# A fourth row buffer in the convolution with later weight copies, a mask as a minimum after the exponential, and three buffers for overflow weights

## The diff under test

The zero row that fills xs first is no tile of its own any more: it is the fourth of four row buffers. The weight copies of the convolution begin at step 16 and go at 32 in 54 steps (before: step 10, 32 in 60). The mask is no matmul: after the exponential VectorE takes the minimum with 0 or 3e38. In the expert stages overflow weights have three buffers, overflow rows four (five before), the rows beyond 128 one (two before); an expert's load is issued as soon as its buffer is free (before, loads from wcat were held until after the next overflow block), and overflow blocks begin one expert later.

```diff
--- before.py
+++ after.py
@@ -400,19 +400,6 @@
                 tr.dma("pool", "wAo", wload(w_out, w_out_d, wB2))
                 for k in range(2, OWN // TW):
                     load_xt(k)
-                zrow = sb(st_, "zrow", [128, D], BF16)
-                zB = Buf("zrow")
-                es32 = zrow[:, :].bitcast(F32)
-                tr.dma("sp", "sink", [(es32[32 * g:32 * g + 1, :], sinkrow_d[g:g + 1, :], (), [zB]) for g in range(4)])
-
-                def SINKS():
-                    for g in range(4):
-                        tr.op("act", lambda e: e.activation(out=esrow[32 * g:32 * g + 1, :], in_=es32[32 * g:32 * g + 1, :], func=AF.Exp),
-                              reads=[zB], writes=[esB])
-                    tr.op("dve", lambda e: e.memset(zrow[:], 0.0), writes=[zB])
-                    tr.dma("pool", "zero", [(xs[0:32 * CAP, :].rearrange("(a p) d -> p a d", p=128),
-                                           zrow[:].bitcast(U16).unsqueeze(1).to_broadcast([128, 32 * CAP // 128, D]), [zB], xsB)])
-
                 ns = norm_scratch(st_)
                 xn = [sb(st_, "xnA%d" % i, [128, NCH, TW], BF16) for i in range(2)]
                 xnB = [parts("xnA%d" % i) for i in range(2)]
@@ -427,7 +414,19 @@
                 y = [sb(st_, "y%d" % i, [128, NCH, TW], BF16) for i in range(2)]
                 yB = [parts("y%d" % i) for i in range(2)]
                 tr.op("dve", lambda e: e.memset(u[:, :, 0:2], 0.0), writes=uB)
-                S = dispatch_setup(st_, 0, L0_MOE_TILES, 1, ns=norm_scratch(st_, NCH), nxr=3)
+                S = dispatch_setup(st_, 0, L0_MOE_TILES, 1, ns=norm_scratch(st_, NCH))
+                zrow, zB = S["xr"][3], S["xrB"][3]
+                es32 = zrow[:, :].bitcast(F32)
+                tr.dma("sp", "sink", [(es32[32 * g:32 * g + 1, :], sinkrow_d[g:g + 1, :], (), [zB]) for g in range(4)])
+
+                def SINKS():
+                    for g in range(4):
+                        tr.op("act", lambda e: e.activation(out=esrow[32 * g:32 * g + 1, :], in_=es32[32 * g:32 * g + 1, :], func=AF.Exp),
+                              reads=[zB], writes=[esB])
+                    tr.op("dve", lambda e: e.memset(zrow[:], 0.0), writes=[zB])
+                    tr.dma("pool", "zero", [(xs[0:32 * CAP, :].rearrange("(a p) d -> p a d", p=128),
+                                           zrow[:].bitcast(U16).unsqueeze(1).to_broadcast([128, 32 * CAP // 128, D]), [zB], xsB)])
+
                 psA = {"ss": 6}
                 tiles = L0_CONV_TILES
                 NT = len(tiles)
@@ -536,8 +535,8 @@
                         f_()
                     for _, f_ in sorted([f for f in todo if isinstance(f, tuple)], key=lambda f: -f[0]):
                         f_()
-                    if k < len(seq) and k >= 10:
-                        stage_upto(0, (k - 9) * 32 // 60)
+                    if k < len(seq) and k >= 16:
+                        stage_upto(0, (k - 15) * 32 // 54)
                     if k == len(seq) - 1:
                         for e in range(3):
                             load_w(0, e)
@@ -791,25 +790,25 @@
             with ExitStack() as st_:
                 NB = sum(n // 128 for (_, n) in tiles)
                 T2 = CAP - 128
-                NW, NXO, NXT = 3, 5, 5
+                NW, NXO, NXT, NWO = 3, 4, 5, 3
                 J = NOV[l]
                 w = [arena[:, i, :] for i in range(NW)]
                 wB = [slotB(i) for i in range(NW)]
-                wo1 = sb(st_, "wov", [128, 6144], BF16)
-                wo = [wo1[:, :], arena[:, 3, :]]
-                woB = [[Buf("wov")], slotB(3)]
+                wo1 = [sb(st_, "wov%d" % i, [128, 6144], BF16) for i in range(2)]
+                wo = [wo1[0][:, :], arena[:, 3, :], wo1[1][:, :]]
+                woB = [[Buf("wov0")], slotB(3), [Buf("wov1")]]
                 xo = [sb(st_, "xo%d" % i, [128, D], BF16) for i in range(NXO)]
                 xoB = [Buf("xo%d" % i) for i in range(NXO)]
                 for i in range(NXO):
                     tr.op("pool", lambda e: e.memset(xo[i][:], 0.0), writes=[xoB[i]])
-                for i in range(2):
+                for i in range(NWO):
                     tr.op("pool", lambda e: e.memset(wo[i], 0.0), writes=woB[i])
                 O = {"rx": o_rx[l], "rw": o_rw[l], "B": ovB[l]}
                 with ExitStack() as s2:
                     xg = [sb(s2, "xg%d" % i, [128, D], BF16) for i in range(3)]
                     xgB = [Buf("xg%d" % i) for i in range(3)]
-                    xh = [sb(s2, "xh%d" % i, [128, D], BF16) for i in range(2)]
-                    xhB = [Buf("xh%d" % i) for i in range(2)]
+                    xh = [sb(s2, "xh", [128, D], BF16)]
+                    xhB = [Buf("xh")]
                     xT = [sb(s2, "xT%d" % i, [128, NCH, CAP], BF16) for i in range(NXT)]
                     xTB = [parts("xT%d" % i, 2) for i in range(NXT)]
                     xU = [sb(s2, "xU%d" % i, [128, NCH, 128], BF16) for i in range(3)]
@@ -820,7 +819,8 @@
                     hdB = [Buf("hd%d" % i) for i in range(2)]
                     ym = [sb(s2, "ym%d" % i, [128, D], F32) for i in range(2)]
                     ymB = [Buf("ym%d" % i) for i in range(2)]
-                    yh = [sb(s2, "yh%d" % i, [T2, D], F32) for i in range(2)]
+                    yh_ = sb(s2, "yh", [2 * T2, D], F32)
+                    yh = [yh_[T2 * i:T2 * i + T2, :] for i in range(2)]
                     yhB = [Buf("yh%d" % i) for i in range(2)]
                     yo = [sb(s2, "yo%d" % i, [128, D], F32) for i in range(2)]
                     yoB = [Buf("yo%d" % i) for i in range(2)]
@@ -829,7 +829,7 @@
                     def load_x(e):
                         p = e % 3
                         if e % 4 == 0:
-                            g, q = e // 4, (e // 4) % 2
+                            g, q = e // 4, 0
                             tr.dma("sp", "xh%d" % q, [(xh[q][:].bitcast(U16), xs[4096 + g * 128:4096 + (g + 1) * 128, :], xsB, [xhB[q]])])
                         tr.dma("sp", "xg%d" % p, [(xg[p][:].bitcast(U16), xs[e * 128:(e + 1) * 128, :], xsB, [xgB[p]])])
 
@@ -838,7 +838,7 @@
                         tr.idma("xo%d" % p, [(xo[p][:].bitcast(U16), O["rx"][:, ovcol[j]:ovcol[j] + 1], xs[:], False, NSLOT - 1, xsB + [O["B"]], [xoB[p]])])
 
                     def load_wo(j):
-                        p = j % 2
+                        p = j % NWO
                         tr.idma("wo%d" % p, [(wo[p], O["rw"][:, ovcol[j]:ovcol[j] + 1], wcat_d[l][:], False, NE * 128 - 1, [O["B"]], woB[p])])
 
                     for e in range(3):
@@ -849,7 +849,7 @@
                     ovcol = [i // 2 + (half if i % 2 else 0) for i in range(J)]
                     for e in range(NE):
                         seq.append(("m", e))
-                        want = -(-(e - 1) * J // (NE - 2)) if e > 1 else 0
+                        want = -(-(e - 2) * J // (NE - 3)) if e > 2 else 0
                         while done < min(want, J):
                             seq.append(("o", done))
                             done += 1
@@ -858,7 +858,7 @@
                         kind, i = seq[k]
                         if kind == "m":
                             return i, CAP, w[i % NW], wB[i % NW], xT[i % NXT], xTB[i % NXT]
-                        return i, 128, wo[i % 2], woB[i % 2], xU[i % 3], xUB[i % 3]
+                        return i, 128, wo[i % NWO], woB[i % NWO], xU[i % 3], xUB[i % 3]
 
                     def turn(src, sB):
                         b = nxt[0] % 2
@@ -886,7 +886,7 @@
                             return
                         if i % 4 == 0:
                             g = i // 4
-                            b, pv = turn(xh[g % 2], xhB[g % 2])
+                            b, pv = turn(xh[0], xhB[0])
                             for r in range(4):
                                 s = (i + r) % NXT
                                 take("act" if r % 2 else "dve", xT[s][:, :, 128:CAP], pv[:, :, 32 * r:32 * r + 32], xTB[s][1], b)
@@ -930,23 +930,18 @@
                         p = i % 2
                         if kind == "m":
                             tr.op("dve", lambda e: e.tensor_copy(out=ym[p][:], in_=y2(4, 128)), reads=[PB[4], PB[5]], writes=[ymB[p]])
-                            tr.op("act", lambda e: e.activation(out=yh[p][:], in_=y2(6, T2), func=AF.Copy),
+                            tr.op("act", lambda e: e.activation(out=yh[p], in_=y2(6, T2), func=AF.Copy),
                                   reads=[PB[6], PB[7]], writes=[yhB[p]])
                             tr.dma("sp", "ym%d" % p, [(ys[i * 128:(i + 1) * 128, :], ym[p][:].bitcast(I32), [ymB[p]], [ynew()])])
-                            tr.dma("sp", "yh%d" % p, [(ys[4096 + i * T2:4096 + (i + 1) * T2, :], yh[p][:].bitcast(I32), [yhB[p]],
+                            tr.dma("sp", "yh%d" % p, [(ys[4096 + i * T2:4096 + (i + 1) * T2, :], yh[p].bitcast(I32), [yhB[p]],
```

(34 more changed lines are left out.)

## The program it belongs to

```python
h = concat(meta_tokens, x)                                   # D_MODEL = 1024
b, c, v = split(rms_norm(h) @ w_in); u = c * v               # layer 0: convolution of width 3
h = h + (b * (u[t-2] * cw[0] + u[t-1] * cw[1] + u[t] * cw[2])) @ w_out
h = h + moe(rms_norm(h))                                     # 32 experts in 4 groups, 2 for each token
k, v = split(rms_norm(h) @ w_kv); k = rope(k)                # 4 key/value heads
q = rope(rms_norm(h) @ w_q)                                  # layer 1: 16 heads of 64
s = q . k / 8, only where 0 <= qpos - kpos < 128, else -1e30
p = softmax(concat(s, sink))[..., :-1]
h = h + (p @ v) @ w_o
h = h + moe(rms_norm(h))
out = rms_norm(h)                                            # meta tokens dropped
# moe: the best of 4 groups, in it the best 2 of 8 experts;
#      out += weight_e * ((silu(t @ w_gate[e]) * (t @ w_up[e])) @ w_down[e])
```

## Baseline

| | before |
|---|---|
| time, median of 3 runs (lowest to highest) | 1888.91 us (1885.78 to 1893.54) |
| profiled execution, its own time / span of the slowest core | 1888.96 us / 1887.9 us |
| spans of the 8 cores | 1857.4 to 1887.9 us |
| busy: PE, DVE, ACT, POOL | 1374.8, 784.3, 806.6, 556.0 us |
| convolution with its dispatch | about 0 to 441 us |
| expert stage of layer 0 | about 441 to 876 us |
| attention with the combination of layer 0 | about 876 to 1442 us |
| expert stage of layer 1 | about 1442 to 1795 us |
| final combination and norm | about 1795 to 1888 us |
| weight copies wst<-wcat | 76 of 768 KB, 18.8 us from issue to landing |
| 128x1024 on DVE in attention (L1159, float32) | 1.28 to 1.31 us each |

### One profiled run, no edit

The page is one execution under the profiler, slowest core; times in us unless marked ns, Lnnn a source line. Parts: engine busy times, 40 slices in busy tenths (PEclk is TensorE's granted clock), DMA queues, the critical chain, the costliest instruction groups (busy, mean ns, idle before and its releaser), DMA issues.

```text
span 1887.9 us, 34378 instructions; the slowest of 8 cores (1857.4 to 1887.9 us)
## 1 busy us (share of the span) xinstructions
PE 1374.8 (73%) x11371; PEld 969.8 (51%) x11467; DVE 784.3 (42%) x2116; ACT 806.6 (43%) x1592; POOL 556.0 (29%) x596
## 2 busy tenths in 40 slices
PE   3899299953487586773589888889853688788744
PEld 2787277732366465652335444454332566666533
DVE  2667177763122132221334555555452223232267
ACT  2454155431133233332476667566631234343354
POOL 4001111215132232322544333423214333232270
PEclk8999699976788798886788889889875899898965
DMA  9999987953989789687999545753683698889687
GB/s 166 263 222 113 129 116 110 161 112 110 201 208 218 192 212 238 151 216 176 168 144 152 114 86 105 137 90 73 91 156 123 167 263 213 273 225 278 181 282 253
DMA packets 104966, 325.18 MB, mean 172 GB/s; under 512 B 35009, under 2 KB 45633, under 8 KB 95960
## 3 DMA queue, kind: packets, MB, share of 16 engines
q0 software_dynamic: 63968, 191.22, 57.1%
q1 hardware_dynamic: 40824, 131.75, 20.1%
HBM read 574.05 MB, written 171.44 MB: 395 GB/s over the span
## 4 chain that ended last, share of the span: by engine, by line
PE 44%; DMA 30%; DVE 8%; issue 8%; ACT 7%; POOL 2%; DVEq 0%; ACTq 0%; another core or an unknown queue 0%; POOLq 0%; SPq 0%
PE psb L906 10%; DMA sb_wov<-wcat,sb_o_rw 8%; DMA sb_arena<-wcat 7%; PE psb L445 6%; DMA xs<-sb_xr,sb_slot 5%; PE psb L925 5%; DMA sb_arena<-wcat,sb_o_rw 4%; PE psb L1203 4%; PE psb L1260 3%; PE psb L614 3%; DMA sb_arena<-w_in 2%; PE psb L496 2%; PE psb L868 2%; PE psb L1298 2%; PE psb L1263 2%
## 5 line engine op out<-in xcount | busy, mean ns | idle before, releaser
L913 DVE TENSOR_TENSOR sb_hd<-psb,sb_sil 128x256 bf16<-128x256 f32 (+1 forms) x128 | 58.6, 458 | 515.3 <-PE psb L906 481.6
L906 PE MATMUL psb<-sb_xT,sb_arena 128*128 128x160 bf16 x2048 | 185.9, 260 | 77.3 <-DMA sb_arena<-wcat 76.1
L906 PEld LDWEIGHTS psb<-sb_xT,sb_arena 128*128 128x128 bf16 x2048 | 172.7, 110 | 103.9 <-issue 103.0
L445 PE MATMUL psb<-sb_xnA,sb_arena 128*128 128x256 bf16 (+1 forms) x1728 | 199.7, 275 | 16.2 <-DMA sb_arena<-w_in 11.7
L445 PEld LDWEIGHTS psb<-sb_xnA,sb_arena 128*128 128x128 bf16 x1728 | 166.6, 102 | 40.5 <-issue 21.4
L925 PE MATMUL psb<-sb_arena,sb_hd 128*32 128x512 bf16 (+1 forms) x600 | 157.3, 390 | 2.5 <-issue 0.8
L162 POOL DMA_INDIRECT xs<-sb_xr,sb_slot x66 | 68.3, 1035 | 263.2 <-DVE sb_cv L464 108.5
L933 ACT ACTIVATE sb_yh<-psb 32x1024 f32<-32x1024 f32 x64 | 64.8, 1013 | 182.6 <-PE psb L925 182.6
L911 ACT ACTIVATE sb_sil<-psb 128x256 f32<-128x256 f32 (+1 forms) x128 | 52.8, 412 | 209.2 <-PE psb L906 208.5
L875 ACT ACTIVATE sb_xT<-psb 128x1024 bf16<-128x1024 bf16 (+1 forms) x96 | 76.1, 810 | 127.7 <-PE psb L868 76.0
L1287 DVE TENSOR_TENSOR sb_OT<-psb,sb_rden 64x256 bf16<-64x256 f32 x128 | 53.3, 417 | 172.4 <-ACT sb_rden L1284 99.6
(11 more groups left out here) (187 smaller groups left out, 2750.8 us busy)
## 6 DMA issues: line engine op xcount, KB each, us to landing
wst<-wcat POOLq DMA_DIRECT2D x76, 768.0 KB, 18.8
sb_arena<-wst SPq DMA_DIRECT2D x38, 1536.0 KB, 15.4
sb_arena<-wcat POOLq DMA_DIRECT2D x26, 1536.0 KB, 15.1
ys<-sb_ym SPq DMA_DIRECT2D x64, 512.0 KB, 10.5
sb_xg<-xs SPq DMA_DIRECT2D x64, 256.0 KB, 8.2
xs<-sb_zrow POOLq DMA_DIRECT2D x1, 10240.0 KB, 95.7
sb_h<-xT POOLq DMA_DIRECT2D x8, 1024.0 KB, 63.7
ys<-sb_yh SPq DMA_DIRECT2D x64, 128.0 KB, 9.9
```

The lines of the kernel that those rows point to most:

```text
L445: tr.op("pe", lambda e: e.matmul(ph(bank, half, n), lhsT=wcol(j, c, part), rhs=xn[p2][:, c, :n], start=(c == 0), stop=(c == NCH - 1)), rea ...
L906: tr.op("pe", lambda e: e.matmul(ps[:, bank * 512 + f * n:bank * 512 + (f + 1) * n], lhsT=w_[:, col:col + 128], rhs=x_[:, c, 0:n], start=( ...
```

## On the chip

New time over old: 0.9457, so faster.

The change makes the kernel faster: its time is 0.9457 of the time before, 95% interval 0.9417 to 0.9498. With 1888.4 us before (median of 4 runs) that is 1786 us, 102.5 us less. The four runs after were 1784.13, 1788.92, 1821.96 and 1823.26 us; in the two long ones one die ran at a lower clock, so their plain median of 1805.44 us mixes two conditions, and the ratio leaves them out. The profiled execution took 1784.13 us, its slowest core, core 0 as before, 1783.1 us.

What follows compares the result with a forecast made beforehand. Each place had its own bound: scatters queued behind weight copies in convolution, TensorE in attention, waits for weights in the expert stages. 34 + 5 + 26 + 10 = 75 us, from 1888.9 to about 1814 us, range 1778 to 1850 us.

Steps and rivals of the forecast that it cites:

- the expert term: Expert stages: third overflow buffer and expert loads not held smooth the weights' arrival; 5 us for each of two stages.
- a share of 0.84: Expert stages: DMA share while TensorE sits idle 115 of 375 us for weights; the bytes stay the same.
- way to the other side: Expert loads delay about 20 real overflow blocks 4 us each, attention gives nothing: 80 us lost, 39 won, 1930 us; slower 0.04.
- the large term: Convolution, 150 to 240 us: scatters no longer wait behind weight copies; 90 us of work take 56 us, 34 us back.
- 5 us more at the end: Convolution: 5 us gained of the 13.5 us scatter wait, as copies now come faster.
- the 20 us that were forecast: Convolution: with about seven copies ahead of it instead of ten, the first scatter goes out some 20 us earlier.
- 26 us of the 41 us of mask matmuls: Attention: 128 mask matmuls leave TensorE's stream, 41 us; ScalarE and rotary work take some back, leaving 26 us.
- at most 1.3 us for the minimum: Attention: VectorE's minimum takes at most 1.3 us, beside the logarithm and exponential of the unit before.

## Looking back

### Why the prediction was right, and where its terms were not

The prediction said 1814 us (1778 to 1850), 75 us less, and a change faster with 0.92. The kernel came out 102.5 us faster, about 1786 us. Direction and range held, the range in part by luck: one term was 50 us too small and two others together some 21 us too large, 17 in the convolution and about 4 in attention. With the expert term alone put right the sum would have said 1764 us, below the range.

**The main cause is in the expert stages, and that term was mis-sized.** The prediction gave a third overflow weight buffer, and expert loads no longer held back, 5 us for each of two stages, since "the bytes stay the same". With the expert-stage part alone undone the kernel took 1846.4 us, ratio 0.9773 against 0.9457: it is worth 60 us, more than half of the gain. The bytes did stay the same. But DMA was busy for only 0.81 of 435 us in layer 0 and 0.79 of 348 us in layer 1. After the change the shares are 0.90 and 0.89, with the same 352 us of DMA work in layer 0. The gaps are best read as the time in which TensorE waited for a transfer and so freed no buffer for the next; with the same work the stage lasted from 389 us to 447 us, as only buffers and order of issue were changed. The prediction had a share of 0.84 before it and priced it as if it left no room; there was up to 0.16 x 375 = 60 us in that stretch alone.

**What TensorE waited for was mostly empty.** The prediction's way to the other side spoke of about 20 overflow blocks with weights to load, a number that no row shows. In layer 1 on the slowest core the software queue moved 14.21 MB, of which nine expert loads are 14.16 MB: no overflow block had rows. In layer 0 at most two of 33 had. Such a load moves next to nothing, but takes its turn in the queue: with two overflow buffers an empty one, issued 2 us behind an expert load, landed 15.8 us later, with TensorE waiting. The third buffer issues it one overflow block ahead. Waits for overflow weights in layer 0 fell from 70.1 to 12.6 us, and all waits for weights there from 107.9 to 76.9 us.

**The way to the other side was real, and the third buffer closes it.** It said that expert loads which go ahead of overflow loads make these wait. With two buffers and loads at once the kernel took 0.998 of the time before, against 0.985 with two buffers and loads held; with three buffers the same edit turns round, from 0.967 held to 0.946 at once. So neither edit made the 60 us alone: the third buffer is worth 33 us (19 us either way) beside held loads and 99 us beside loads at once.

**Convolution: the large term held, and two losses were missed.** The prediction counted 34 us from the scatters that no longer wait behind weight copies, and 5 us more at the end. The 34 us came as said. The first scatter went out at 154.5 us in place of 172.3 us, near the 20 us that were forecast, and the stall is gone: TensorE was busy for 82.9 of the 90 us from 150 to 240 us, in place of 52.8. From the router matmuls of the first full tile to those of the sixth it took 224.5 us before (142.38 to 366.87) and 188.5 us after (150.06 to 338.56), 36 us less. Yet the stage got only 21.9 us shorter: 7.7 us were lost ahead of that stretch and 6.4 us behind it. The first loss: the zero row became a row buffer, and so the sink row's load slid behind the router weights on SyncE's queue; ScalarE waited 21 us for it. With that load put first again 6.2 us came back at the first full tile and 3.7 us at the end of the convolution. The second stands where the prediction had 5 us of gain: at 354.67 us a scatter still waited 28.4 us on the chain, where one of 13.5 us had stood, with the DMA engines busy for 1.00 of 340 to 392 us. That the copies, begun later and issued faster, are the cause is a reading; no run moved them. Nor was it tried whether the fourth buffer or the later start alone would do, and the convolution's part was not run by itself; some 21 us also remain when 60 and 22 us are taken from 102.5.

**Attention: right sign, size open.** The prediction counted 26 us of the 41 us of mask matmuls. With the mask as a matmul again the kernel lost 22 us, 12 us either way, and core 0's stage 12.7 us. TensorE lost 35.7 us of busy time in that stage (444.5 to 408.8 us), but its place on the chain went in part to VectorE and ScalarE: waits of TensorE for the minimum (13.9 us) and for the rotary products (21.4 us, before 15.2 us) grew. The prediction had at most 1.3 us for the minimum; it takes 0.69 us in the median, but four took 2.6 to 3.2 us.

### What to carry to other kernels

A stage with a DMA share of 0.8 is not at its floor: multiply share and length, and the difference to the length is the most that more lookahead can win (here 83 of 435 us, of which 44 were won). A transfer costs the wait for what stands ahead of it in its queue, even when it moves nothing (here 15.8 us), so buffers are best counted for the small or empty transfers behind large ones. And an edit that issues large loads sooner should be tried together with the buffers of what it overtakes; alone it measured as a loss here, of 26 us, 19 us either way.

### What the runs showed of the hardware

An indirect load whose list is empty is not free. In layer 1's expert stage 93 such transfers and 13,392 packets under 512 B stand together, 144 for each if all are theirs. With two overflow buffers a trace shows one such load issued 2 us behind a 1.5 MB load in the same queue and landing after 15.78 us. The Trainium skill, page "DMA: Bandwidth & Descriptors", section "Queues, rings and completion order", says, where it treats the queues of SyncE and ScalarE, that each DMA engine consumes a ring's descriptors in order. This row, from GpSimd's queue, fits the same order.

VectorE's minimum (bfloat16, 128x1024, two inputs) is slow when GpSimd works beside it. Of the 64 in the kernel after, nine took over 1 us, each beside a GpSimd operation with two inputs. All 64, then the ones at 925.90 and 1026.54 us, each followed by GpSimd beside it:

```profile
L1257 DVE TENSOR_TENSOR sb_PT<-sb_PT,sb_mask x64: 676/692/3210, 884.3 to 1293.0; 128x1024 bf16<-128x1024 bf16 x64
```

```profile
925.90 1.82 DVE L1257 TENSOR_TENSOR sb_PT<-sb_PT,sb_mask 128x1024 bf16<-128x1024 bf16 x1 [5.19 <-ACT sb_PT L1254]
```

```profile
925.00 2.17 POOL L1177 TENSOR_TENSOR sb_arena<-sb_h,sb_rstd 128x1024 f32<-128x1024 f32 x1 [5.02 <-ACT sb_rstd L318]
```

```profile
1026.54 3.21 DVE L1257 TENSOR_TENSOR sb_PT<-sb_PT,sb_mask 128x1024 bf16<-128x1024 bf16 x1 [2.42 <-ACT sb_PT L1254]
```

```profile
1024.32 2.17 POOL L1177 TENSOR_TENSOR sb_arena<-sb_h,sb_rstd 128x1024 f32<-128x1024 f32 x1 [9.11 <-ACT sb_r_gsh L637]
1026.43 0.56 POOL L145 DMA_DIRECT2D wst<-wcat  x1
1027.00 2.19 POOL L1177 TENSOR_TENSOR sb_arena<-sb_h,sb_rstd 128x1024 f32<-128x1024 f32 x1
```

The first minimum ends 0.55 us after the product that was under way when it began, the second 0.56 us after GpSimd's second product, so nearly all of the minimum's own 0.69 us came after it. The Trainium skill, page "SBUF — State Buffer", section "SBUF: two separate sides", says that the port pair which both engines share is an exclusive lock, held for the whole instruction by whichever starts first, a VectorE operation with two SBUF inputs (against a GpSimd operation that reads SBUF) or a GpSimd operation. The first row agrees. The second agrees as to the lock but not as to who gets it: by these rows the minimum began 0.46 us before the product that it ended behind. Times of GpSimd are rough in a profile, and no run settles it.
